# Prompt and decode attention of an NSA layer: one phase of interleaved slots in place of three phases in a row

**Profile.** How to read it: one execution, slowest core, us unless ns; L and a number is a source line. 1 busy time by engine, 2 the same in 40 slices (tenths; PEclk the granted TensorE clock), 3 DMA queues, 4 the chain that set the end, 5 groups by cost and what they waited for, 6 DMA issues and landing times. The chain is left out here.

```text
span 3081.7 us, 43424 instructions
## 1 busy us (share of the span) xinstructions
PE 2596.3 (84%) x16870; PEld 2301.8 (75%) x16870; DVE 1597.5 (52%) x2550; ACT 1029.5 (33%) x1842; POOL 174.4 (6%) x144
## 2 busy tenths in 40 slices
PE   6997778999692878787999874779998997678999
PEld 6886546999672878536999774569997886546999
DVE  3343633655537644276655455456564343634655
ACT  3221523543342111104543531135434212523543
POOL 0000001001000000002001013010010000002011
PEclk9798878999896988558999886679998797889999
DMA  5531463555220000003554420235543541373553
GB/s 209 180 104 57 163 216 123 165 164 158 89 90 16 1 1 1 31 23 110 165 164 145 130 75 1 89 121 166 164 156 123 169 132 65 127 245 113 167 164 98
DMA packets 109826, 360.58 MB, mean 117 GB/s; under 512 B 12868, under 2 KB 14788, under 8 KB 106180
## 3 DMA queue, kind: packets, MB, share of 16 engines
q1 hardware_dynamic: 107332, 353.79, 35.5%
q10 hardware_dynamic: 2304, 4.20, 0.4%
HBM read 345.97 MB, written 28.61 MB: 122 GB/s over the span
## 5 line engine op out<-in xcount | busy, mean ns | idle before, releaser
L610 DVE TENSOR_TENSOR parts<-ring,parts 128x1024 fp32r<-128x1024 f32 x320 | 407.2, 1275 | 333.2 <-ACT parts L538 333.1
L538 ACT ACTIVATE parts<-ring 128x1024 fp32r<-128x1024 f32 x320 | 338.6, 1061 | 519.1 <-PE bank L491 499.6
L489 PE MATMUL bank<-hidden_high,parts 128*128 128x288 f32 x1280 | 380.6, 297 | 0.0
L489 PE MATMUL bank<-uh,parts 128*128 128x288 f32 x1280 | 379.7, 297 | 0.0
L490 PE MATMUL bank<-hidden_low,parts 128*128 128x288 f32 x1280 | 377.7, 295 | 0.0
L490 PE MATMUL bank<-ul,parts 128*128 128x288 f32 x1280 | 377.7, 295 | 0.0
L491 PE MATMUL bank<-hidden_high,parts 128*128 128x288 f32 x1280 | 376.4, 294 | 0.0
L491 PE MATMUL bank<-uh,parts 128*128 128x288 f32 x1280 | 376.4, 294 | 0.0
L491 PEld LDWEIGHTS bank<-uh,parts 128*128 128x128 f32 x1280 | 241.1, 188 | 0.0
L491 PEld LDWEIGHTS bank<-hidden_high,parts 128*128 128x128 f32 x1280 | 241.1, 188 | 0.0
L490 PEld LDWEIGHTS bank<-hidden_low,parts 128*128 128x128 f32 x1280 | 240.2, 188 | 0.4
(11 more groups left out here) (476 smaller groups left out, 4644.8 us busy)
## 6 DMA issues: line engine op xcount, KB each, us to landing
ring<-in_wts SPq DMA_DIRECT2D x430, 512.0 KB, 4.7
xp<-in_cmp SPq DMA_DIRECT2D x112, 256.0 KB, 3.0
raw<-in_slc SPq DMA_DIRECT2D x64, 256.0 KB, 3.5
shared<-in_slc SPq DMA_DIRECT2D x64, 256.0 KB, 3.5
out_win_out<-in_win SPq DMA_DIRECT2D x16, 1016.0 KB
raw<-in_winT SPq DMA_DIRECT2D x8, 1024.0 KB, 6.2
shared<-in_winT SPq DMA_DIRECT2D x8, 1024.0 KB, 6.2
w<-in_w SPq DMA_DIRECT2D x2, 2048.0 KB, 9.4
```

Of the source, the lines that this page charges most:

```text
L489: pe.matmul(out, wh, src_h(k), start=(start and k == 0), stop=False)
L538: act.activation(parts[:, t % NHIGH, 0, :], quarter(t), ACT.Copy).then_inc(s["high_made"], 1)
L610: dve.tensor_tensor(parts[:, t % NHIGH, 1, :], quarter(t), parts[:, t % NHIGH, 0, :].bitcast(F32), ALU.subtract).then_inc(s["split"], 1)
```

**Timings so far.**

- median of 3 runs: 3082.84 us (3077.18 to 3085.81)
- profiled execution: 3083.54 us, its span 3081.7 us
- mean granted clock of PE: 0.867 of 2.4 GHz
- busy in the span: PE 2596.3 us (84%), DVE 1597.5 (52%), ACT 1029.5 (33%), POOL 174.4 (6%)
- HBM: 122 GB/s over the span

**Reference program.**

```python
q, cmp_rows, slc_rows, win_rows, gate = nsa_project(u, pos, w_in, g_q, g_ks, g_kw)
kcmp, vcmp = nsa_compress(cmp_rows, pe, w1, w2, g_kc)      # blocks of 32 tokens
s = einsum('btghd,bcgd->bghtc', qg, kcmp) * scale
p_cmp = where(ok, softmax(where(ok, s, NEG_INF)), 0.0)
o_cmp = einsum('bghtc,bcgd->btghd', p_cmp, vcmp)
imp = sum(p_cmp, axis=2)            # importance of blocks of 64 tokens
_, sel = top_k(score(imp), n_sel)   # the selected blocks' keys and values: kg, vg
o_slc = einsum('bghtk,bgtkd->btghd', softmax(einsum('btghd,bgtkd->bghtk', qr, kg) * scale), vg)
o_win = einsum('bghtk,bkgd->btghd', softmax(where(okw, einsum('btghd,bkgd->bghtk', qr, win_k) * scale, NEG_INF)), win_v)
o = o_cmp * g[..., 0:1] + o_slc * g[..., 1:2] + o_win * g[..., 2:3]
```

**Change tried.** Phases 3 to 5 become one. After a shortened setup PE, ACT, DVE and POOL go through slots x = 2 to 19. In slot x PE turns the weights of job x-2, scores job x, and multiplies the values of job x-2; the decode pairs begin at x = 2, 6, 10 and 14, and each has its pieces in six slots, a first half ahead of the scores and a second half at the end of the slot. The pieces are, by slot from the pair's start: compressed scores, then new and window scores; importance and selected scores; transposes 0, then 1; transposes 2, then 3 and the window's value products; selected, new and compressed value products and the combination; output transposes.

Further parts of it:

- The causal mask is added on PE, by a product of the identity and the mask in fp32r into the scores' bank. DVE takes the maxima from the banks and no longer copies; ACT takes the exponentials from the banks. Scores have banks 0 and 1 alone, transposes bank 2, outputs bank 3, and decoding banks 4 to 7.
- The scaling of a job's weights moves from DVE to POOL.
- A job of 128 keys has its four transposes copied in one; the compressed values of four jobs are multiplied at the end of each four. The compressed scores of both chunks are done in the setup.
- The transposes of new values and gates, their copies, and `qb`, `qbr` and `knew` move into the compression phase: 17 transposes in five of its slots, five copies on ACT, and the layout copies on DVE.
- All of `w1` goes through the ring, in the place of slabs 6 and 7 of the layer. Slab 6 is loaded behind the last page group, and slab 7 after the last pair's value products.
- Pages and windows are loaded in 24 groups of 1 MB into ten areas, six in `raw` and four in the ring. The first four are issued in the compression phase, six more at the phase's start, and the rest as pairs finish (`d_pv`).

The diff, cut to its core (`begin(x, k)` is the pair whose piece k falls into slot x; decode pieces and the setup keep their operations):

```diff
+GROUPS, HERE = 6, 6
+AREAS = HERE + 2 * SLAB // (4 * 4 * P)
+JOBS = [(c, t) for c in range(NCH) for t in range(KT)]
...
+def group_area(ch, raw, G):
+
+    at = G % AREAS
+    if at < HERE:
+        return cut(raw, at * 16 * P, 4, 4 * P)
+    at -= HERE
+    return ch.ring[:, at // 2, at % 2 * 16 * P:(at % 2 + 1) * 16 * P].rearrange("p (a b) -> p a b", a=4)
+
+
+def area_free(G):
+
+    return (G - AREAS) // GROUPS + 1 if G >= AREAS else 0
...
+def load_group(ch, sp, n_, raw, pt, G):
+
+    bp, g = G // GROUPS, G % GROUPS
+    dst = group_area(ch, raw, G)
+    if g < 2:
+        sp.dma_start(dst, ch.dram[f"winT{n_}"][2 * bp + g]).then_inc(ch.win_loaded[bp % 2], 16)
+    else:
+        b, j0 = 2 * bp + (g - 2) // 2, g % 2 * 4
+        for j in range(4):
+            page = sp.value_load(pt[0:1, b * NPG + j0 + j:b * NPG + j0 + j + 1], min_val=0, max_val=79)
+            sp.dma_start(dst[:, j, :].unsqueeze(1), ch.dram[f"slc{n_}"][bass.ds(page, 1), :, :].rearrange("a p c -> p a c")).then_inc(ch.slc_loaded[bp % 2], 16)
...
-                sp.dma_start(w1[:, PAIRS * CMPH:], dram["w1"][2 * n_ + 1, :, 0:W1_HERE * CMPH]).then_inc(ch.w1_loaded, 16)
+                    if t < 16:
+                        load_quarter(ch, sp, first + t // 4 + 2, t % 4)
+                    else:
+                        load_w1(sp, 0, t - 16)
+                for j in range(1, 4):
+                    load_w1(sp, 1, j)
                 sp.wait_ge(s["gates_split"], 1)
-                load_slab(ch, sp, first + 7)
+                load_w1(sp, 1, 0)
 
             @s["block"].tensor
...
+                sp.wait_ge(s["made"], UNITS - 2)
+                for G in range(4):
+                    load_group(ch, sp, n_, raw, pt, G)
...
+        turn_at = (26, 34, 42, 50, 66)
...
+                for G in range(4, 10):
+                    load_group(ch, sp, n_, raw, pt, G)
...
+                for G in range(10, GROUPS * DB // 2):
+                    if area_free(G) > area_free(G - 1):
+                        sp.wait_ge(s["d_pv"], area_free(G))
+                    load_group(ch, sp, n_, raw, pt, G)
+                load_slab(ch, sp, first + 6)
+                sp.wait_ge(s["d_pv"], DB // 2)
+                load_slab(ch, sp, first + 7)
+                sp.wait_ge(s["stored"], 48 * DB)
...
+                def scores(n):
+
+                    c, t = JOBS[n]
+                    K = CH * (c + 1)
+                    if n:
+                        pe.wait_ge(s["exp_done"], 4 * n)
+                    for hh in range(2):
+                        pe.matmul(ch.bank[hh][:, 0:2 * K].rearrange("p (b k) -> p b k", b=2)[:, :, K - CH:K], identr[:, :], causalr[:, :, :],
+                                  start=True, stop=False, skip_group_check=True)
+                    for br in range(2):
+                        for hh, pp in heads:
+                            mm = pe.matmul(ch.bank[hh][:, br * K:(br + 1) * K], qr[pp, t, c * CH:(c + 1) * CH], kv[pp, 4 + 4 * br + t // 4, 0:K],
+                                           start=False, stop=True, skip_group_check=True)
+                    mm.then_inc(s["s_done"], 1)
...
+                for x in range(2, LAST + 1):
+                    if x - 2 < NJ:
+                        turn(x - 2, 0)
+                    first_half(x)
+                    if x - 2 < NJ and JOBS[x - 2][0]:
+                        turn(x - 2, 1)
+                    if x < NJ:
+                        scores(x)
+                    if x == 2:
+                        pe.wait_ge(s["pc_done"], 1)
+                        pe.wait_ge(s["vb_done"], 1)
+                        for c in range(NCH):
+                            mm = pe.transpose(ch.bank[5][:, c * P:(c + 1) * P], pc[:, c, :], ch.c("ident"))
+                        mm.then_inc(s["pct_t"], 1)
+                    if x - 2 < NJ:
+                        values(x - 2)
+                    second_half(x)
+
...
+            @s["block"].gpsimd
+            def _(pool):
+                for n, (c, t) in enumerate(JOBS):
+                    j, K = n % 2, CH * (c + 1)
+                    pool.wait_ge(s["factored"], n + 1)
+                    pool.tensor_tensor(pr[:, j, :, 0:K], pr[:, j, :, 0:K], hst[:, j, 3, :].unsqueeze(2).broadcast_to((P, 4, K)), ALU.mult).then_inc(s["scaled"], 1)
...
+                for x in range(2, LAST + 1):
+                    if x - 2 < NJ:
+                        copy(x - 2, 0)
+                    for k, j in ((2, 0), (3, 2)):
+                        bp = begin(x, k)
+                        if bp is not None:
+                            decode_copy(bp, j)
+                    bp = begin(x, 5)
+                    if bp is not None:
+                        decode_out(bp)
+                    if x - 2 < NJ and JOBS[x - 2][0]:
+                        copy(x - 2, 1)
+                    if x < NJ:
+                        exp(x)
+                    if x == 2:
+                        act.wait_ge(s["pct_t"], 1)
+                        act.activation(pcT.rearrange("p a t -> p (a t)"), ch.bank[5][:, 0:2 * P], ACT.Copy).then_inc(s["pct_c"], 1)
+                    bp = begin(x, 0)
+                    if bp is not None:
+                        decode_exp(bp, 0, pcs, 1)
+                        decode_exp(bp, 2, pw, 2)
+                    bp = begin(x, 1)
+                    if bp is not None:
+                        decode_exp(bp, 1, ps, 3)
+                    for k, j in ((2, 1), (3, 3)):
+                        bp = begin(x, k)
+                        if bp is not None:
+                            decode_copy(bp, j)
+                    if 0 <= x - 2 < NJ and (x - 2) % 4 == 3:
+                        out(x - 2)
+                act.wait_ge(s["o_copied"], 4)
+                act.wait_ge(s["d_ocopy"], 16)
+
+            @s["block"].gpsimd
...
+                for x in range(2, LAST + 1):
+                    if 3 <= x <= NJ:
+                        factor(x - 1)
+                    first_half(x)
+                    if x < NJ:
+                        shift(x)
+                    second_half(x)
...
```

More of the change, by code:

```diff
@@ new lines, in decode_out @@
+                            src = ch.bank[7][pp, hp * P:(hp + 1) * P].rearrange("p (b a s g t) -> p a s b g t", b=2, a=2, s=2, g=GQ)[:, hp, hh, :, :, :]
+                            dst = oT[pp, 4 * hp:4 * hp + 4, SEQ + 8 * bp:SEQ + 8 * (bp + 1)].rearrange("p g (b t) -> p b g t", b=2)
+                            act.activation(dst, src, ACT.Copy).then_inc(s["d_ocopy"], 1)
+                for hp in range(2):
+                    act.activation(ksq[:, hp, :], cmpT[:, hp, :], ACT.Square).then_inc(s["squared"], 1)
@@ new lines, in _ @@
+                act.activation(identr[:, :], ch.c("ident"), ACT.Copy).then_inc(s["built"], 1)
+                act.activation(causalr[:, :, :], ch.c("causal").unsqueeze(1).broadcast_to((P, 2, CH)), ACT.Copy).then_inc(s["built"], 1)
+                act.wait_ge(s["meaned"], 2)
+                for hp in range(2):
+                    act.activation(ksq[:, hp, :], ksq[:, hp, :], ACT.Sqrt).then_inc(s["rooted"], 1)
+                exp(0)
+                for n in range(4):
+                    act.wait_ge(s["vcs_t"], n + 1)
+                    act.activation(vcs[:, 2 * n:2 * n + 2, :].rearrange("p b c -> p (b c)"), ch.bank[6 + n % 2][0:NCS, :], ACT.Copy).then_inc(s["vcs_c"], 1)
@@ new lines, in _ @@
+                dve.wait_ge(s["vcp_t"], 1)
+                step(dve.tensor_copy(vcp[0:NCP, :], ch.bank[2][0:NCP, 0:2 * P]), s["vcp_c"])
+                step(dve.memset(sel[:, 2, 0:1], 0.0))
+                step(dve.memset(sel[:, 2, 15:16], 0.0))
+                shift(0)
+                dve.wait_ge(s["rooted"], 2)
+                step(dve.reciprocal(ksq, ksq))
+                step(dve.scalar_tensor_tensor(kcn[:, :, :], cmpT[:, 0:2, :], ch.p(f"gkc{n_}"), ksq, ALU.mult, ALU.mult), s["kcn_done"])
@@ new lines, in _ @@
+                dve.wait_ge(s["cs_done"], 1)
+                scv = sc.rearrange("p c (t s) b -> p c s t b", s=2)
+                for c in range(NCH):
+                    for f in range(2):
+                        dve.tensor_tensor(scv[:, c, f, :, :], ch.bank[6 + f][:, c * KT * NCP:(c + 1) * KT * NCP].rearrange("p (t b) -> p t b", t=KT),
+                                          ch.c(f"cmpneg{c}").unsqueeze(1).broadcast_to((P, KT, NCP)), ALU.add).then_inc(s["cs_masked"], 1)
+                dve.wait_ge(s["cs_masked"], 4)
@@ new lines, in _ @@
+                step(ins, s["vb_done"])
+                dve.wait_ge(s["cs_exp"], 1)
+                step(dve.tensor_reduce(st[:, 1, :].unsqueeze(2), flat, AX.X, ALU.add))
+                step(dve.reciprocal(st[:, 2, :], st[:, 1, :]))
+                half = st[:, 2, :].rearrange("p (c h) -> p c h", c=NCH)
+                step(dve.tensor_tensor(half, half, gt[:, 0:NCH, 0:NH], ALU.mult))
+                for c in range(NCH):
```

(1 more changed line is left out.)

790 lines of the change are left out of this document (374 added, 416 removed).

**Effect.** Run time went down by 3.4%.

The changed kernel took 2979.43 us (median of 4 runs, 2971.68 to 2982.47) beside 3082.61 us for the kernel before. The ratio is 0.9663 (95% interval 0.9640 to 0.9686): 103 us less, where 48 were forecast. A second set of 5 runs gave 0.9670 (0.9656 to 0.9684). The direction was right, and the gain forecast was less than half of the gain measured.

What follows compares the result with a forecast made beforehand. The NSA stages, 456.3 us in two layers, were taken as bound by chains hopping between PE, DVE and ACT, no engine full. Per layer 200 + 2 + 2 = 204 us, both 408, 48 less: 3035 us, range 2998 to 3070.

Steps and rivals of the forecast that it cites:

- Prices of PE's pieces: PE's work in the slots of one layer, priced piece by piece at 2.4 GHz: 129 us.
- The clock's term: New phase, per layer: clock 0.83, 53 us of work at 1.2 GHz taking 1.45 times as long, adding 17 us.
- (a): After the selected scores: PE idle 2.9 us while ACT's prompt copy stands behind the decode exponential.
- (c): After the window scores: PE idle 3 us until ACT's decode exponential, then the prompt's exponential and copy, are done.
- (b): In 256-key jobs alone: PE idle 1.6 us for the late prompt exponential and a decode copy on ACT.
- `pT`: Channel phase's start: this load, queued behind slab 7, lands 0 to 5 us late; 2 us taken per layer.
- Pages in slot 7: Groups 10 and 11, requested after the first d_pv, land after PE wants them: 2 us of waiting.
- The setup: Phase's start: DVE's chain to kcn lasts to 12 us, then compressed scores, 7.2 at low clock; loop starts at 20.
- Rival 1: Whole phase: the clock stays high because decode fills the gaps; 78 us less, 3005 us; chance 0.18.
- Rival 2: Whole phase: gaps drop the clock to 0.75; 26 us less, 3057 us; chance 0.22.
- Rival 3: Slots: the POOL and DVE lock is exposed, DVE's two-input pieces wait for scalings; 38 us, 3073 us; chance 0.07.
- Rival 4: Page groups 10/11, 16/17, 22/23 come late, 14 us of PE waiting each, 84 us: 3119 us; chance 0.08.

Runs made afterwards that it cites:

- run 1: Changed kernel with the decode value products issued one sequence's 64 columns after the other's, not alternating: 3009.67 us, ratio 0.9764.
- run 3: Kernel before the change with only the decode value products alternating between the two sequences' halves: 3061.64 us, ratio 0.9935.
- run 8: Changed kernel with all orders of PE's records undone: value products half after half, new-key and window scores by quarter: 3007.94 us, ratio 0.9760.
- run 2: Changed kernel with both the decode's and the prompt's value products issued one half of 64 columns after the other: 3005.27 us, ratio 0.9745.
- run 5: Changed kernel with ACT's window and selected decode exponentials one slot later, behind the prompt copies: 2960.17 us, ratio 0.9610.
- run 6: Changed kernel with the prompt's scaling moved back from POOL to DVE: 2982.65 us, ratio 0.9685.

**Why the prediction came out wrong.**

**The step that failed** is "Prices of PE's pieces", the 129 us: the loop's work takes 100 us at 2.4 GHz (115 us less the estimated 15 for the clock). The difference is 29 us a layer. By groups at full clock, from start to start and rounded:

- Window and selected values were priced at "48 records at 5.62/29 = 0.19 us", as if PE ran one record at a time, the exchange of two loops in the code notwithstanding. They took 1.95 and 3.6 us instead of 3.0 and 6.0: 14 us a layer. Runs 1 and 3 show it from both sides. The Trainium skill ("TensorEngine Tiling (Array Packing)", "Key Properties") says that different tiles can load weights and multiply in parallel. The Trainium skill ("TensorEngine Tiling (Array Packing)", "Theoretical Speedup") gives up to 2x for a dimension of 64 or less. The trace agrees in kind, with 6.25 against 3.6 us, 1.7x, and adds that the order of the products decides whether the gain comes.
- Decode scores were priced at 2.8 and 2.5 us from rows partly at 1.2 GHz, though the part says "At 2.4 GHz". At full clock they take 1.9 and 1.1: 9 us a layer. Run 8 shows that it isn't the new order. New-key values, 1.9 taken and 1.4 found, are 2 more.
- The prompt's value products take 1.03 us for 16 records and 0.59 for 8, from start to start, where 1.51 and half of it were taken: 5 us. Run 2 shows the part of the 16.
- The scores of jobs 0 and 1 and the first transposes are in the 129 us and run ahead of the loop as it is cut here: 2 us, which is a matter of counting.
- The causal products were taken as 0.25 us a job and took 0.42, close to the bound of 0.45: 2 us the other way.

**The clock's term** was too small, though it looks right. "I take 0.83" for the whole phase was near the 0.80 measured, and 15 us in the loop is near 17. But the 17 were meant for the whole phase, and the phase holds a setup at 0.50 where the loop had 0.85. PE was busy at the low level for 20.7 + 34.8 = 55.5 us, 6.8 of them priced low already. The other 48.7 us are close to the forecast's 53 and cost about 22 us by the factor of 1.8. The factor was the misreading: the 2.26 us of the earlier trace rows hold a change of level, with a mean clock of 0.66 over them. All at 1.2 GHz, the same group of the kernel before takes 2.88 us, 1.8 times 1.58 and not 1.45 times:

```profile
351.53 2.88 PE L2196 MATMUL bank<-shared,vtok 128*64 128x128 f32 x16
```

**What was right.** The waits: 35.4 us of PE's idle time against 34, and each of the three within 0.6 us of its forecast, at the place and with the releaser named. The two totals are closer than the parts: several waits of 0.4 to 0.7 us for DVE had no term. Run 5 shows for (a) and (c) that their cause is ACT's order; (b) was not put to a test. The 17 transposes in the compression stage: PE's time grew by 1.8 us where 2 were forecast, and the stage by 0.4 only. `pT`: 2 us taken; PE waited for it 7.4 and 7.1 us, against 4.5 and 5.1 in the kernel before. Pages in slot 7: 2 us taken, 3.5 and 4.0 found:

```profile
345.50 1.07 PE L2268 MATMUL bank<-ring,qbr 128*32 128x512 f32 x2 [3.49 <-DMA raw<-in_slc]
```

The setup was longer because of PE, not of DVE. Its 64 compressed scores took 6.84 us, all at the low clock, and that was within the forecast's 7.2:

```profile
290.58 6.84 PE L2315 MATMUL bank<-kcn,shared 64*128 64x8 f32 x64
```

But they started 15.7 us after 274.9 and not 12. `kcn` was ready at 13.2 us; PE was still turning the compressed values and scoring job 1, at 1.2 GHz, work for which the forecast's setup had no term.

**The rivals.** Rival 1 (clock high, 3005) has the nearest time and not its mechanism: the loop's clock was 0.85. That the kernel takes 3005 to 3008 us with PE's orders as before (runs 2 and 8) is a coincidence with its number, since the loop's clock was 0.88 to 0.89 there. Those runs also show what the change brings without the order of the loops over halves, 2.40 to 2.55% or 74 to 79 us; the other 23 to 28 come from that order. The 74 to 79 us belong to the interleaving together with the mask on PE, the moved setup and the new loads. No run takes these apart, except that the scaling on POOL is worth some 5 us or nothing (run 6). Rival 2 had 0.75 for the phase, and it was granted 0.80. Rival 3's lock exists (run 6), and no wait of PE shows it. Rival 4's late pages cost 3.5 and 4.0 us, in slot 7 alone.

**What to carry to other kernels.**

Price a piece from a group at full clock, and check it on a second instance, before charging the clock separately. When a change exchanges two loops around products that use half of PE's columns, look for pairs: alternate the halves, and their records start together; it was worth 20 us in the old kernel with nothing else changed. After an interleaving, list PE's remaining waits with their releasers: when most name one in-order engine, look at what stands ahead in its queue. Moving two of ACT's instructions by a slot was worth 18 us here, beside 103 for the whole change.

**What was not expected of the hardware.**

- Products on two tiles of 64 columns ran 1.7 times as fast in alternating order (3.6 us for 32 records) as one half after the other (6.25), with equal records of 0.38 us in both. Where a half had only 4 records in a row, both orders took the same (0.66 and 0.67 us for 8 records, run 2).
- Records of PE did not start in the order of the program: with one half after the other, the second half's first record started ahead of the last three of the first half (run 1).
- Ten added records of no use, 2.3 us of PE, in an idle gap of 2.6 us kept PE at 2.4 GHz behind it. The whole kernel, with such fillers in six gaps, won 9 us, which is at the edge of the noise.
- The dearer orders of runs 1, 2 and 8 were granted a higher clock in the loop (0.88 to 0.89 against 0.85).
- Small DVE instructions (128x32 and 128x2) took 1.35 and 1.30 us beside POOL's scaling and 0.24 and 0.16 without it; here no wait of PE shows it. The Trainium skill ("SBUF — State Buffer", "Who interferes with whom") calls the port pair that the two engines share an exclusive lock. The trace agrees: a DVE instruction of 1.78 us from 375.35 and POOL's scaling of 1.89 us from 375.20 end within 0.04 us of each other.
